# Attention stage: exponentials ahead of the high copies, the difference ahead of the low parts

## The chip, the cores and the metric

The kernel runs on one core of one Trainium2 chip. The metric is the device time of one launch in microseconds; the runs shown of the kernel before are three, with their median. A profile is one further execution; its times are taken from its own span.

## The reference, cut to what matters

One decoder layer is computed on a sequence of 1024 tokens of width 1024. The change lies in its differential causal attention (8 heads, two score maps per head, queries in blocks of 128 rows):

```python
sc = einsum('bhcqd,bhckd->bhcqk', q_blk, kt)      # c: the two maps
sc = where(causal, sc, -inf)
p = softmax(sc, axis=-1)
p_diff = p[:, :, 0] - lam * p[:, :, 1]
o = einsum('bhqk,bhkv->bhqv', p_diff, vt)
o = rms_norm(o, subln_g) * (1.0 - lambda_init)
```

Before it stand an RMS norm and the input projection, behind it the gates, the convolution and pooling branches, the output projection and the feed-forward part.

## The kernel before, in words

TensorE multiplies in a reduced 32-bit format, so that every operand is kept as two parts: a high part (ScalarE's copy into that format) and a low part (VectorE's subtraction of the high part from the original). A product is three passes: high by high, high by low, low by high.

The attention runs head by head, each head in 8 steps, one for each block of 128 query rows; step i has (i + 1) blocks of 128 keys. Heads and steps are counted from 0. Heads 1 to 6 run in a hardware loop of three turns with two heads each. While head h is worked on, TensorE also computes the projection of the next head's keys and queries (kt, qt), a quarter or so in each step, through one PSUM bank, and ScalarE and VectorE evacuate it in steps 1, 3, 5 and 7. In step 7 VectorE's half of that evacuation (line 1639) is put inside the difference, between its scale (line 1649) and its long instruction (line 1653): this is the argument `ahead`.

The order of each engine's work is written out in its own `step_of`; semaphores join them.

- **TensorE**, step i: scores(i) (line 2431; they wait until the exponentials of step i-1 have read the same banks), transposition of difference(i-1) (line 2339), a part of the next projection (line 2415), the values product of step i-2 (lines 2453 and 2455), the transposition of the output row y of step i-4 (line 2339, from y_row), then scores(i+1). Difference(i-1) goes through PSUM bank TB[0] for its first four blocks and TB[1] for those from the fifth on; the y transposition goes through TB[1]. Before it writes a bank, `transpose_rows` waits until everything transposed into that bank so far has been evacuated:

```python
def transpose_rows(b, src, blocks=4):
    wait_for(pe, tr_free[b], tr[b].at())
    ...
def y_transposed(i):
    pe.wait_ge(y_ready, t.at(-3))
    transpose_rows(1, y_row[:, i % 2, :], 1)
```

- **VectorE**, step i: mask of the diagonal block (line 1660), two maxima (line 1663), y row of step i-3 (line 1671, waits for a scale that GpSimd works out), low part of the transposed difference(i-1) (line 1550, tile pt; it signals tr_free), difference(i) (lines 1648, 1649, 1653; waits for both exponentials), projection halves and weight splits, the sum of the values product of step i-2 (line 1678), low part of y of step i-4 (line 1550, tile y_out).
- **ScalarE**, step i: high part of the transposed difference(i-1) (line 951, tile pt; waits for its transposition), the two exponentials (line 1072; each waits for its maximum), weight splits, the projection's half, then small work of steps i-2 and i-4.

GpSimd works out the y rows' scale and issues part of the DMAs; SyncE loads the weights, two buffers ahead, once their splits are done.

Of the kernel before, what the change touches and what calls it, by code (L numbers as in the profile page):

```python
# [58 lines left out]
def wait_for(eng, sem, value):  # L59

    if not isinstance(value, int) or value > 0:
        eng.wait_ge(sem, value)
# [10 lines left out]
def build(nc, x, g_pre_mix, w_in, b_gate, lambda_q1, lambda_k1, lambda_q2, lambda_k2, subln_g,  # L73
# [9 lines left out]
    TT = S // P  # L83
# [19 lines left out]
    with ctx:  # L103
# [841 lines left out]
        def _(act):  # L945
# [17 lines left out]
            def split_ring(free):  # L963
                split(ring[:, r.slot(2), HH, :], free=free)
                r.next()
# [5 lines left out]
            def transposed_hi(b, dst, blocks=4):  # L971
                wait_apart(act, act_passed, tr_done[b], tr[b].at(1))
                copy(dst, ps[:, TB[b], 0:P * blocks].rearrange("p (k t) -> p k t", t=P)).then_inc(tr_hi, 1)
                tr[b].next()
# [54 lines left out]
            def proj_hi_of(par, which, half, first=False):  # L1029

                act.wait_ge(proj_done, p.at(1))
                copy((kt, qt)[which][:, par, HH, HALF * half:HALF * (half + 1)], ps[:, proj_bank(first, half), :],
                     scale=(1.0, HD ** -0.5)[which]).then_inc(proj_hi, 1)
                p.next()

            def raw_gates(which, half):

                act.wait_ge(proj_done, p.at(1))
                copy(gates_raw[:, which, HALF * half:HALF * (half + 1)], ps[:, PROJ_BANK, :]).then_inc(proj_lo, 1)
                p.next()  # L1040

            def first_gates():

                act.wait_ge(diff_ready, HEADS * TT)
                act.wait_ge(small_landed, 16 * 5)

                act.wait_ge(proj_lo, p.at())
                for m in range(2):
                    act.activation(merged[:, m, :], gates_raw[:, m, :], ACT.Sigmoid, bias=bias_g[:, m:m + 1])\
                        .then_inc(gates_first, 1)  # L1050
# [15 lines left out]
            def exps(i, c):  # L1066

                w = P * (i + 1)
                act.wait_ge(max_ready, t.at() * 2 + (c + 1))

                wait_for(act, diff_ready, t.at(-1))
                act.activation(e_t[:, i % 2, c, 0:w],  # L1072
                               ps[:, 2 * c:2 * c + 2, :].rearrange("p a b -> p (a b)")[:, 0:w], ACT.Exp,
                               bias=neg_max[:, i % 2, c:c + 1], accum_out=sums[:, i % 4, c:c + 1])\
                    .then_inc(exp_done, 1)

            def take_u_lo(i):

                act.wait_ge(pv_done, t.at(-1))

                wait_for(act, u_ready, t.at(-2))
                copy(u_lo[:, :], ps[:, U_BANK, HV:2 * HV]).then_inc(u_lo_ready, 1)
# [11 lines left out]
            def y_hi(par, i):  # L1094

                if i == 0:

                    heads_out.next()
                    act.wait_ge(y_free, heads_out.at())
                transposed_hi(1, y_out[:, par, HH, P * i:P * (i + 1)].rearrange("p (k t) -> p k t", t=P), 1)  # L1100

            def step_of(par, i, lag=0, first=False, last=False):

                if lag < 2 and not (first and i < 1):

                    wait_for(act, pv_done, t.at(-2))
                    before = (i - 1) % TT
                    for b in range(before // 4 + 1):
                        blocks = min(4, before + 1 - 4 * b)
                        transposed_hi(b, pt[:, before % 2, HH, 4 * b:4 * b + blocks, :], blocks)  # L1110
                if not lag:
                    exps(i, 0)
                    exps(i, 1)
                if lag == 1:
                    split_ring((proj_done, p.at()))
                    first_gates()
                if not lag:
                    if i == 1:
                        split_weights(1, par)
                    if i == 2 and not last:  # L1120
                        split_weights(0, par)
                    if i == 6 and last:
                        split_ring((proj_done, p.at()))
                    if i % 2 == 1:
                        if last:
                            raw_gates(i // 4, i // 2 % 2)
                        else:
                            proj_hi_of(1 - par, i // 4, i // 2 % 2)
                if lag < 3 and not (first and i < 2):
                    take_u_lo((i - 2) % TT)  # L1130
                if not (first and i < 4):
                    y_hi(par if i >= 4 else 1 - par, (i - 4) % TT)
                if lag < 3 and not (first and i < 2):
                    square_o((i - 2) % TT)
                t.next()

            def split_weights(which, par):

                split(proj_weights(which, par, HH), free=(proj_done, p.at()))
                r.next()  # L1140
# [363 lines left out]
            for g in range(4, STEPS):  # L1504
# [9 lines left out]
                if g >= 5 * FC + 4 and g % 2 == 1 and (g - 5 * FC - 4) // 2 < 4:  # L1514
                    i = (g - 5 * FC - 4) // 2
# [6 lines left out]
                if 6 * FC + 4 <= g < 6 * FC + 8:  # L1522
                    i = g - 6 * FC - 4
# [13 lines left out]
        def _(dve):  # L1537
# [98 lines left out]
            def proj_lo_of(par, which, half, first=False):  # L1636
                dve.wait_ge(proj_hi, p.at(1))
                buf, s = (kt, qt)[which], slice(HALF * half, HALF * (half + 1))
                dve.scalar_tensor_tensor(buf[:, par, LL, s], ps[:, proj_bank(first, half), :], (1.0, HD ** -0.5)[which],
                                         buf[:, par, HH, s].bitcast(F32), ALU.mult, ALU.subtract)\  # L1640
                    .then_inc(proj_lo, 1)
                p.next()

            def difference(i, ahead=None):

                w, s, b = P * (i + 1), i % 4, i % 2
                dve.wait_ge(exp_done, t.at(1) * 2)
                did(dve.reciprocal(rsums[:, s, :], sums[:, s, :]))
                did(dve.tensor_scalar(d_scale[:, b:b + 1], sums[:, s, 0:1], rsums[:, s, 1:2], neg_lam[:, :],
                                      ALU.mult, ALU.mult))  # L1650
                if ahead:
                    ahead()
                dve.scalar_tensor_tensor(diff[:, b, 0:w], e_t[:, b, 1, 0:w], d_scale[:, b:b + 1],  # L1653
                                         e_t[:, b, 0, 0:w], ALU.mult, ALU.add).then_inc(diff_ready, 1)
# [12 lines left out]
            def y_of(i):  # L1667

                dve.wait_ge(o_scaled, t.at(-2))

                dve.scalar_tensor_tensor(y_row[:, i % 2, :], u_row[:, i % 2, :],
                                         o_scale[:, i % 2:i % 2 + 1], g_sub[:, :], ALU.mult, ALU.mult)\
                    .then_inc(y_ready, 1)
# [9 lines left out]
            def step_of(par, i, lag=0, first=False, last=False):  # L1683
                if not lag:
                    masked(i)
                    maximum(i, 0)
                    maximum(i, 1)
                if lag < 4 and not (first and i < 3):
                    y_of((i - 3) % TT)
                if lag < 2 and not (first and i < 1):  # L1690
                    before = (i - 1) % TT
                    for b in range(before // 4 + 1):
                        blocks = min(4, before + 1 - 4 * b)
                        transposed_lo(b, lambda s: pt[:, before % 2, s, 4 * b:4 * b + blocks, :], blocks)
                if not lag:
                    freed_first = i == TT - 1 and not last
                    difference(i, (lambda: proj_lo_of(1 - par, 1, 1)) if freed_first else None)
                if lag == 1:
                    split_next()
                if not lag:  # L1700
                    if i == 2 and not last:
                        split_weights(0, par)
                    if i == 6 and last:
                        split_next()
                    if i % 2 == 1 and not last and not freed_first:
                        proj_lo_of(1 - par, i // 4, i // 2 % 2)
                    if i == 1:
                        split_weights(1, par)
                if lag < 3 and not (first and i < 2):
                    sum_u((i - 2) % TT)  # L1710
                if not (first and i < 4):
                    y_lo(par if i >= 4 else 1 - par, (i - 4) % TT)
                t.next()
# [1064 lines left out]
```

## Time and profile before

| | us |
|---|---|
| median of 3 runs | 1774.13 |
| lowest, highest | 1773.9, 1774.43 |
| profiled execution, its time | 1773.49 |
| its span, first to last instruction | 1771.9 |

The attention's first scores start at 126.17 us of the span, its last head's at 434.01, and the last transposed difference at 479.83. Times in the rows are microseconds from the span's start; a matmul's end is modelled, and an instruction's modelled end can lie a little behind the start of the next one on its engine. A bracket at a row's end is the time that the engine sat idle ahead of it, and what ended that.

### The profile page before, as it was taken

What the parts mean: (1) busy time and instruction counts of PE and PEld (TensorE: products, weight loads), DVE (VectorE), ACT (ScalarE), POOL (GpSimd) and SP (SyncE); (2) the same over time, 40 slices, a digit from 0 to 9 for tenths busy, and PEclk for the clock granted to TensorE, in tenths of its full rate; (3) what the DMA queues carried; (4) which work ended last, traced back from release to release, by engine and by line L of the source; (5) the groups of instructions that cost most, each with busy time, mean ns of one, the idle gap of its engine ahead of it and who ended that gap; (6) DMA issues with size and microseconds to landing.
All of it is one profiled execution on the core that took longest, in us unless ns stands there. A gap on an engine that the chain in (4) does not pass through costs nothing.

```text
span 1771.9 us, 25048 instructions
## 1 busy us (share of the span) xinstructions
PE 1761.2 (99%) x8509; PEld 1456.7 (82%) x8509; DVE 1145.9 (65%) x1851; ACT 735.2 (41%) x1478; POOL 253.0 (14%) x559
## 2 busy tenths in 40 slices
PE   9999999999999999999999999999999999999998
PEld 7888888888888888888888888888888888888886
DVE  5328989899885764441465655776665655567676
ACT  5316666666743333442231123343333333344553
POOL 3221222222120001112100102101010100000011
PEclk9999999999999999999999999999999999999999
DMA  7321222222132213327735712223322322673443
GB/s 243 142 84 49 72 73 71 72 71 72 58 144 90 77 65 106 120 82 256 244 107 166 249 60 95 95 95 121 111 104 101 121 89 90 233 282 95 147 143 126
DMA packets 139115, 213.69 MB, mean 121 GB/s; under 512 B 7618, under 2 KB 95170, under 8 KB 138003
## 3 DMA queue, kind: packets, MB, share of 16 engines
q1 hardware_dynamic: 110240, 108.54, 19.4%
q0 software_dynamic: 28784, 104.04, 16.0%
q8 instruction: 46, 0.75, 0.2%
q14 instruction: 43, 0.34, 0.1%
q10 hardware_dynamic: 2, 0.00, 0.0%
HBM read 150.17 MB, written 62.39 MB: 120 GB/s over the span
## 4 chain that ended last, share of the span: by engine, by line
PE 97%; DVE 1%; issue 0%; ACT 0%; DMA 0%; POOL 0%; DVEq 0%; POOLq 0%; ACTq 0%
PE ps L2331 27%; PE ps L2665 22%; PE ps L2531 16%; PE ps L2721 12%; PE ps L2415 11%; PE ps L2431 3%; PE ps L2339 3%; PE ps L2453 2%; PE ps L2455 1%; DVE neg_max L1663 0%; DMA x_tile<-in_x_dram 0%; DVE ring L1550 0%; DVE pt L1550 0%; DVE ps L1660 0%; DVE diff L1653 0%
## 5 line engine op out<-in xcount | busy, mean ns | idle before, releaser
L2721 PE MATMUL ps<-d_op 128*128 128x512 f32 x924 | 210.3, 389 | 0.1
L2721 PEld LDWEIGHTS ps<-d_op 128*128 128x128 f32 x924 | 173.3, 188 | 36.8 <-DVE d_op L1550 0.5
L2665 PE MATMUL ps<-s_op,t_op_T 128*128 128x512 f32 x720 | 169.9, 389 | 0.0
L2415 PE MATMUL ps<-xn,ring 128*128 128x512 f32 x672 | 167.0, 398 | 0.0
L2665 PEld LDWEIGHTS ps<-s_op,t_op_T 128*128 128x128 f32 x720 | 135.1, 188 | 28.1
L2415 PEld LDWEIGHTS ps<-xn,ring 128*128 128x128 f32 x672 | 122.5, 188 | 24.7 <-issue 0.2
L2531 PE MATMUL ps<-s_op,x_op_T 128*128 128x512 f32 x540 | 127.4, 389 | 0.0
L2531 PEld LDWEIGHTS ps<-s_op,x_op_T 128*128 128x128 f32 x540 | 101.4, 188 | 21.0
L2665 PE MATMUL ps<-hn,t_op_B 128*128 128x512 f32 x480 | 115.1, 389 | 0.0
L2665 PEld LDWEIGHTS ps<-hn,t_op_B 128*128 128x128 f32 x480 | 90.1, 188 | 18.7
L1072 ACT ACTIVATE e_t<-ps,neg_max 128x256 f32<-128x256 f32 (+7 forms) x128 | 94.1, 740 | 16.6 <-DVE neg_max L1663 15.1
L1550 DVE TENSOR_TENSOR t_op_B<-pair,t_op_B 128x512 fp32r<-128x512 f32 x60 | 41.4, 690 | 90.6 <-ACT t_op_B L951 90.6
L951 ACT ACTIVATE d_op<-rf_pieces 128x512 fp32r<-128x512 f32 x87 | 53.8, 629 | 106.6 <-PE ps L2721 101.1
L1550 DVE TENSOR_TENSOR d_op<-rf_pieces,d_op 128x512 fp32r<-128x512 f32 x87 | 59.3, 692 | 59.9 <-ACT d_op L951 59.9
L1663 DVE TENSOR_REDUCE neg_max<-ps 128x1 f32<-128x256 f32 (+7 forms) x128 | 91.0, 753 | 2.2
L2331 PE MATMUL ps<-w_v,xn 128*128 128x512 f32 x384 | 89.9, 393 | 0.0
L2331 PE MATMUL ps<-w_o,ring 128*128 128x512 f32 x384 | 89.0, 391 | 0.0
L2331 PE MATMUL ps<-xn,ring 128*128 128x512 f32 x384 | 88.7, 391 | 0.0
L2331 PE MATMUL ps<-ya,ring 128*128 128x512 f32 x384 | 87.8, 389 | 0.0
L1550 DVE TENSOR_TENSOR ring<-raw,ring 128x1024 fp32r<-128x1024 f32 x42 | 51.3, 1220 | 54.8 <-ACT ring L951 54.8
L2531 PE MATMUL ps<-xn,x_op_B 128*128 128x512 f32 x360 | 86.3, 389 | 0.0
L2331 PEld LDWEIGHTS ps<-ya,ring 128*128 128x128 f32 x384 | 72.1, 188 | 14.9
(270 smaller groups left out, 3395.3 us busy)
## 6 DMA issues: line engine op xcount, KB each, us to landing
pair<-in_w_gate_up_dram SPq DMA_DIRECT2D x20, 1024.0 KB, 5.3
rf_pieces<-s_scratch SPq DMA_DIRECT2D x74, 256.0 KB, 2.6
x_pair<-in_w_in_dram SPq DMA_DIRECT2D x15, 1024.0 KB, 6.3
raw<-in_w_in_dram SPq DMA_DIRECT2D x28, 512.0 KB, 4.0
s_scratch<-gated_ff POOLq DMA_DIRECT2D x40, 256.0 KB, 2.5
gate_in<-gate_scratch POOLq DMA_DIRECT2D x18, 512.0 KB, 3.6
v_scratch<-v_out POOLq DMA_DIRECT2D x32, 256.0 KB, 2.6
vh<-v_scratch POOLq DMA_DIRECT2D x16, 512.0 KB, 5.3
```

The source lines that it names most:

```text
L951: return act.activation(dst, src, ACT.Copy, **kw)
L1072: act.activation(e_t[:, i % 2, c, 0:w], ps[:, 2 * c:2 * c + 2, :].rearrange("p a b -> p (a b)")[:, 0:w], ACT.Exp, bias=neg_max[:, i % 2, c ...
L1550: return dve.tensor_tensor(dst, src, hi.bitcast(F32), ALU.subtract)
L1663: dve.tensor_reduce(neg_max[:, i % 2, c:c + 1], ps[:, 2 * c:2 * c + 2, :].rearrange("p a b -> p (a b)")[:, 0:P * (i + 1)], AX_X, ALU.max, ...
L2331: last = pe.matmul(ps[:, bank, :], lhs, rhs, start=i == 0, stop=i == len(pairs) - 1)
L2339: last = pe.transpose(ps[:, TB[b], P * k:P * (k + 1)], src[:, P * k:P * (k + 1)], ident[:, :])
L2415: last = pe.matmul(ps[:, proj_bank(first, half), :], proj_weights(which, par, a)[:, P * k:P * (k + 1)], xn[:, b, k, HALF * half:HALF * (ha ...
L2431: last = pe.matmul(ps[:, 2 * c + chunk, 0:w], qt[rows, par, a, P * i:P * (i + 1)], kt[rows, par, b, HALF * chunk:HALF * chunk + w], start= ...
L2453: pe.matmul(ps[:, U_BANK, 0:2 * HV], pt[:, i % 2, HH, k, :], vh[:, par, :, k, :], start=k == 0, stop=k == i, skip_group_check=True)
L2531: last = pe.matmul(ps[:, bank, :], x_op[name][:, a, k, :], block(b, k), start=opens and (k, a, b) == (0, HH, HH), stop=(k, a, b) == (3, LL ...
L2665: last = pe.matmul(ps[:, bank, :], t_op[name][:, a, k, :], block(b, k), start=opens and (k, a, b) == (0, HH, HH), stop=(k, a, b) == (3, LL ...
L2721: last = pe.matmul(ps[:, DOWN_BANKS[product][i], :], d_op[:, g % 4, a, P * i:P * (i + 1)], d_op[:, g % 4, 2 + b, :], start=opens and (a, b ...
```

## The change

In each step ScalarE takes its two exponentials ahead of the high copy of the transposed difference of the step before, and VectorE computes the new difference ahead of the low part of the transposed difference of the step before. No instruction is added or taken away, and TensorE's, GpSimd's and SyncE's programs stay as they are.

```diff
@@ scalar engine, step_of
             def step_of(par, i, lag=0, first=False, last=False):
 
+                if not lag:
+                    exps(i, 0)
+                    exps(i, 1)
                 if lag < 2 and not (first and i < 1):
 
                     wait_for(act, pv_done, t.at(-2))
...
                         transposed_hi(b, pt[:, before % 2, HH, 4 * b:4 * b + blocks, :], blocks)
-                if not lag:
-                    exps(i, 0)
-                    exps(i, 1)
                 if lag == 1:
@@ vector engine, step_of
                 if lag < 4 and not (first and i < 3):
                     y_of((i - 3) % TT)
+                if not lag:
+                    freed_first = i == TT - 1 and not last
+                    difference(i, (lambda: proj_lo_of(1 - par, 1, 1)) if freed_first else None)
                 if lag < 2 and not (first and i < 1):
                     before = (i - 1) % TT
                     for b in range(before // 4 + 1):
                         blocks = min(4, before + 1 - 4 * b)
                         transposed_lo(b, lambda s: pt[:, before % 2, s, 4 * b:4 * b + blocks, :], blocks)
-                if not lag:
-                    freed_first = i == TT - 1 and not last
-                    difference(i, (lambda: proj_lo_of(1 - par, 1, 1)) if freed_first else None)
                 if lag == 1:
```

## Rows read from the trace of the kernel before

**Rows 1.** The page: busy time, share of the span and instructions of each engine.
```profile
PE 1761.2 (99%) x8509; PEld 1456.7 (82%) x8509; DVE 1145.9 (65%) x1851; ACT 735.2 (41%) x1478; POOL 253.0 (14%) x559
```

**Rows 2.** Windows: the attention; stretch, length, then engines' busy time, granted clock, DMA.
```profile
126.00:480.00 354.00, 352.64 (x2240) 292.26 (x2239) 316.27 (x706) 230.68 (x644) 74.49 (x204) 1.00 0.21 66
```

**Rows 3.** Timeline of TensorE, head 4 into head 5: start, duration, engine, line, operation.
```profile
322.22 0.65 PE L2339 MATMUL ps<-ident,diff 128*128 128x128 f32 x4
...
331.86 0.28 PE L2339 MATMUL ps<-ident,y_row 128*128 128x128 f32 x1
332.07 1.49 PE L2431 MATMUL ps<-kt,qt 64*128 64x512 f32 x12
...
338.07 0.29 PE L2339 MATMUL ps<-ident,y_row 128*128 128x128 f32 x1
338.29 1.66 PE L2431 MATMUL ps<-kt,qt 64*128 64x512 f32 x12
...
344.79 0.29 PE L2339 MATMUL ps<-ident,y_row 128*128 128x128 f32 x1
345.01 0.55 PE L2431 MATMUL ps<-kt,qt 64*128 64x128 f32 x6
346.98 1.03 PE L2339 MATMUL ps<-ident,diff 128*128 128x128 f32 x8
...
350.97 0.33 PE L2339 MATMUL ps<-ident,y_row 128*128 128x128 f32 x1
```

**Rows 4.** Timeline of VectorE, head 4, steps 3 to 7; same columns.
```profile
320.16 0.55 DVE L1550 TENSOR_TENSOR pt<-ps,pt 128x384 fp32r<-128x384 f32 x1
...
321.30 0.75 DVE L1653 SCALAR_TENSOR_TENSOR diff<-e_t,d_scale 128x512 f32<-128x512 f32 x1
321.97 0.68 DVE L1639 SCALAR_TENSOR_TENSOR kt<-ps,kt 128x512 fp32r<-128x512 f32 x1
...
325.15 0.68 DVE L1550 TENSOR_TENSOR pt<-ps,pt 128x512 fp32r<-128x512 f32 x1
...
327.75 0.43 DVE L1660 TENSOR_TENSOR ps<-ps,mask 128x256 f32<-128x256 f32 x1
...
330.21 0.88 DVE L1550 TENSOR_TENSOR pt<-ps,pt 128x512 fp32r<-128x512 f32 x2
...
332.56 0.68 DVE L1639 SCALAR_TENSOR_TENSOR qt<-ps,qt 128x512 fp32r<-128x512 f32 x1
...
333.61 0.43 DVE L1660 TENSOR_TENSOR ps<-ps,mask 128x256 f32<-128x256 f32 x1
...
336.34 1.01 DVE L1550 TENSOR_TENSOR pt<-ps,pt 128x512 fp32r<-128x512 f32 x2
...
338.91 0.28 DVE L1678 TENSOR_TENSOR u_row<-ps,u_lo 128x128 f32<-128x128 f32 x1
...
339.99 0.43 DVE L1660 TENSOR_TENSOR ps<-ps,mask 128x256 f32<-128x256 f32 x1 [0.60 <-PE ps L2431]
...
342.99 1.15 DVE L1550 TENSOR_TENSOR pt<-ps,pt 128x512 fp32r<-128x512 f32 x2
...
344.70 0.69 DVE L1639 SCALAR_TENSOR_TENSOR qt<-ps,qt 128x512 fp32r<-128x512 f32 x1
...
346.50 0.29 DVE L1678 TENSOR_TENSOR u_row<-ps,u_lo 128x128 f32<-128x128 f32 x1
```

**Rows 5.** Groups of ScalarE, 150 to 560 us: busy, mean ns, idle before, releasers.
```profile
L1072 ACT ACTIVATE e_t<-ps,neg_max 128x768 f32<-128x768 f32 (+7 forms) x118 | 88.4, 754 | 12.4 <-DVE neg_max L1663 10.9
```

**Rows 6.** Timeline of ScalarE, head 4, step 7: the high copies, then the projection's half.
```profile
340.66 0.98 ACT L951 ACTIVATE pt<-ps 128x512 fp32r<-128x512 f32 x2 [0.94 <-PE ps L2339]
...
343.96 0.59 ACT L951 ACTIVATE qt<-ps 128x512 fp32r<-128x512 f32 x1
```

**Rows 7.** Timeline of VectorE and TensorE, last head: masking of step 5, last y transposition.
```profile
461.01 0.43 DVE L1660 TENSOR_TENSOR ps<-ps,mask 128x256 f32<-128x256 f32 x1 [0.54 <-PE ps L2431]
...
478.32 0.28 PE L2339 MATMUL ps<-ident,y_row 128*128 128x128 f32 x1
```

## The prediction

> Steps and heads are counted from 0; "high(i)" is ScalarE's copy of the transposed difference of step i, "low(i)" VectorE's subtraction that follows it, S_i the start of the scores of step i on TensorE. High(i) and low(i) run in step i+1, the y transposition of step i in step i+4.
>
> **What bounds the kernel now.** I read the page's busy shares first, then the stage in which the change lies, then one head of it engine by engine. TensorE is busy 99% of the span, and in the attention (126 to 480 us) it is busy for 352.64 of 354.00 us at a granted clock of 1.00; VectorE has 316.27 us there, 89% [rows 1, 2]. So TensorE sets the pace, and at most 1.4 us of its idle time can be won back. The question is how much slack the chain that feeds TensorE has. The order in which TensorE takes its work in step i is: scores(i), transposition of difference(i-1), a part of the next head's projection, values(i-2), the y transposition of step i-4, scores(i+1). It takes matmuls in that written order, so whatever holds the y transposition holds the next scores.
>
> What holds it: transpose_rows waits until its PSUM bank has been evacuated. The y transposition uses bank 1 of the two, and from the difference of step 4 on (more than four blocks) so does the transposed difference of the same TensorE step. In steps 5, 6, 7 and in step 0 of the next head the y transposition therefore waits for low(i-1), the very instruction that VectorE now does last. In head 4, low(4) starts at 330.21 and takes 0.88, so it ends at 331.09, and the y transposition starts at 331.86: 0.77 us of slack. For low(5) it is 337.35 against 338.07 (0.72), for low(6) 344.14 against 344.79 (0.65) [rows 3, 4]. These three slacks are small, and the change has to be paid out of them.
>
> **ScalarE's part: exponentials ahead of the high parts.** Nothing is added; two instructions pass one or two copies. What could be won is an earlier end of the exponentials, but they mostly start when VectorE's maximum arrives: of the 12.4 us that ScalarE idled before them in 150 to 560 us, 10.9 ended with neg_max [rows 5]. The high copies sit in the time in which VectorE reduces, and I take the gain as 0 (bounds: 0, and the 0.98 us of the widest copy rowed, high(6), if the exponentials queued wholly behind it [rows 6]). What it costs: the copies now come behind the exponentials, and behind them the next projection's evacuation. In steps 1, 3 and 5 that has cover, since VectorE still has difference and low to do. In step 7 it has none: there the difference is written with that projection's low half between its two parts (`ahead`). ScalarE's qt copy starts at 343.96, right after the exponentials, and VectorE's half follows at 344.70. With high(6) (0.98, of which some 0.10 overlaps) between, both come 0.88 later [rows 4, 6]. No DMA is issued by what moves. VectorE's weight splits come about a microsecond later and with them SyncE's reloads of the raw ring, a buffer used steps later: 0.
>
> **VectorE's part: difference ahead of low.** VectorE waits for the exponentials where it used to do low(i-1). Because low(i-1) just filled that wait, the difference does not start earlier; low(i-1) is added behind it. Queued behind the waiting reciprocal are difference(i), low(i-1), the projection's low half, the sum of the values and the next masking; TensorE waits for the first two. I build head 4 step by step on the start times of rows 3 and 4.
> - Steps 1 to 4. VectorE gets later by the lows that no longer fit: 0.47 for low(2) in step 3 and 0.60 for low(3) in step 4, each its duration (0.55, 0.68) less the 0.08 by which the next instruction starts ahead of its end (difference(3) ends at 322.05, the next starts at 321.97) [rows 4]. For low(0) and low(1) in steps 1 and 2 I take 0.47 together: they are 128 and 256 wide, low(2) has 384; between 0 (VectorE waits for GpSimd there too) and twice that. The transposition of difference(3) now needs low(2): it starts at 322.05 - 0.08 + 0.55 + 0.47 + 0.05 = 323.04 instead of 322.22. The 0.05 is the hand-over between engines (scores end at 339.95, the masking that waits for them starts at 339.99) [rows 3, 4]. The masking of step 5 moves from 327.75 to 327.75 + 0.47 + 0.47 + 0.60 = 329.29.
> - Step 5. From the masking to the end of the difference takes 332.56 - 327.75 = 4.81, then low(4) 0.88: 334.98. Hand-over 0.05, y transposition to scores 0.22: S_6 at 335.25 instead of 332.07, that is 3.18 later.
> - Step 6. S_6 to masking 1.54, masking to the end of the difference 338.91 - 333.61 = 5.30, low(5) 1.01, hand-over and y transposition 0.27: 8.12 where it was 6.22. S_7 at 343.37, 5.08 late.
> - Step 7. S_7 to masking 1.70, masking to the projection's half 344.70 - 339.99 = 4.71, the 0.88 from above, from there to the end of the difference 346.50 - 344.70 = 1.80, low(6) 1.15, and 0.27: 10.51 where it was 6.72. S_0 of the next head at 353.88 instead of 345.01: **8.87 late**.
> - Step 0 has low(7) too, but its difference is one block wide and TensorE has 5.96 us from S_0 to the y transposition. Its transposition of difference(7) ends 3.00 after S_0 (346.98 + 1.03); a high and a low as long as those of step 7 behind it, in full series, end at 3.00 + 0.98 + 1.15 = 5.13 [rows 3, 4, 6]. So I take 0 there, up to 1 us where a turn of the loop holds VectorE, and nothing is caught up, since TensorE cannot run faster than before.
>
> In these steps TensorE and VectorE no longer overlap: TensorE waits for low, VectorE for the scores behind it.
>
> **The sum.** Seven heads at 8.9 give 62. The last head has no projection half and VectorE had slack in it: its masking of step 5 stays at 461.01, so S_6 is 461.01 + 4.81 + 0.88 + 0.27 = 466.97, S_7 475.09, and its last y transposition comes at S_7 + 1.70 + 5.82 + 1.15 + 0.05 = 483.81 instead of 478.32 [rows 7]: 5.5 (5.82 is 346.50 - 339.99 less the half's 0.69 [rows 4]). Behind it no moved instruction is left. Together 62.1 + 5.5 = 67.6 us. The profiled execution took 1773.49 us (span 1771.9), 0.6 under the median of 1774.13; with the sum 1841.1 to 1841.7. I forecast **1841 us**. Its own bounds: without the 0.47 of steps 1 and 2 seven heads lose 3.3, without the 0.88 they lose 6.2, so 1832; with twice the first, and the microsecond of step 0 in seven heads, 1852.
>
> **The rivals.**
> - *The clock falls in the new gap.* In step 7 TensorE would be through at about S_7 + 6.50 (where the y transposition stands now) and wait until S_7 + 10.29: 3.8 us idle, once a head, beside 1.8 and 1.9 in steps 5 and 6. All rows of the attention are at 1.00, the level of 2.4 GHz, and none contains such an idle time [rows 2]. If the granted clock came back at 1.2 GHz, the work of step 0 (6 us, TensorE bound) would run at half speed for part of it: half the step costs 3.0 us a head, 7 x 3.0 = 21, thus 1862; the whole step 42, thus 1883. The Trainium skill (TensorE: Matmul & The Clock Gate, section "HAM oscillation — how this bites in real kernels") tells of a kernel whose matmuls wait in every turn of a loop and restart at half clock each time; by it this rival would be the case. No row here shows it either way. Against it: between two such gaps TensorE has 44 us of work with gaps of under 2 us. Chance 0.12.
> - *VectorE alone becomes the bound.* If the y transposition did not hold the scores, the cost would be what VectorE's queue grows by: 0.47 + 0.47 + 0.60 + 0.80 + 0.93 + 1.07 + 0.88 = 5.2 a head, less its wait of 0.60 for the scores of step 7 [rows 4], 4.6 x 7 and some 3 for the last: 1809. For it: VectorE at 89%. Against it: the bank's wait stands in the code. Chance 0.05.
> - *Not slower: the earlier exponentials pay for it.* Place: step 7, where high(6) ends at 341.64 [rows 6], 1.65 after the masking began. If the exponentials really queue behind the copies, and would end earlier by more than the low takes (1.15 in step 7), the difference and the low both end no later than now, every slack of 0.65 to 0.77 stays, and TensorE remains full. The most that this gives is its idle 1.4 us, 1772.7. Against it: the waits for neg_max [rows 5]. That the slacks hide all of it belongs here too: 1774. Chance 0.08.
>
> **How the numbers follow.** Forecast 0.75, clock 0.12, VectorE alone 0.05, not slower 0.08. The time is the forecast's, 1841. The range runs from 1826 to 1866: it takes in the forecast's bounds with a margin for the heads whose rows do not stand here, and the clock rival up to half a step; it leaves out the last two and the upper part of the clock. A change under 0.2% (3.5 us) cannot be told from none. The not-slower case ends almost wholly inside that: faster 0.02, same 0.06, slower 0.92.
>
> **What would show it.** Right: TensorE idle before the y transposition (L2339, y_row) in steps 5, 6 and 7 of each head, ended by VectorE's pt (L1550), longest in step 7 at about 3.8 us; the head's period 53 us instead of 44; VectorE idle before the reciprocal (ended by the exponentials) and before the masking (ended by the scores) grown by several us a head; TensorE's busy share near 95%. Wrong: the y transposition not waiting, or exponentials that begin visibly earlier after neg_max; an attention that ends near 480. The clock rival shows in the granted clock of step 0.

## The result, and the profile after

| | before | after |
|---|---|---|
| median, us | 1774.13 | 1858.24 |
| lowest, highest | 1773.9, 1774.43 | 1857.37, 1859.67 |
| profiled span | 1771.9 | 1856.7 |

The change makes the kernel slower: ratio 1.0475, 95% interval 1.0464 to 1.0486, 84 us more. The forecast was 1841 (67.6 us more), its range 1826 to 1866. Direction, mechanism and most of the size are as forecast; 17 us came from elsewhere, and most of those from the rival that had a chance of 0.12.

Page of the kernel after: busy time, share of the span and instructions; then the granted clock in 40 slices. These answer to [rows 1].

```profile
PE 1790.1 (96%) x8509; PEld 1475.6 (79%) x8509; DVE 1150.1 (62%) x1851; ACT 729.0 (39%) x1478; POOL 252.3 (14%) x559
...
PEclk9998999989999999999999999999999999999999
```

TensorE has the same 8509 matmuls and is now busy for 96% instead of 99% of a longer span, and two slices of the clock show 8 instead of 9: it has come down somewhere.

Who waited for whom in the attention (120 to 580 us) of the kernel after, by engine, longest first: total us, times, longest.

```profile
PE ps L2339 <- DVE pt L1550: 56.0, 38, 3.5
...
DVE rsums L1648 <- ACT e_t L1072: 36.9, 50, 1.0
DVE ps L1660 <- PE ps L2431: 17.6, 19, 2.1
...
ACT e_t L1072 <- DVE neg_max L1663: 87.9, 64, 3.8
```

TensorE's transpositions (L2339) wait 56.0 us for VectorE's low (tile pt). VectorE waits 36.9 us for exponentials, where it used to do the low, and 17.6 us for scores. The exponentials themselves wait for the maximum, 64 times, once in each of the 64 steps, so they cannot start earlier. In step 7 they did not start earlier than before either: from the masking to the first exponential it is 1.73 us in both kernels (head 4 before, 339.99 to 341.72; head 2 after, 278.88 to 280.61). Only in step 0 inside a turn of the loop is it less, 0.79 us (head 2 after) instead of 1.78 (head 4 before).

Timeline of TensorE, kernel after, steps 3 to 7 of head 2 and step 0 of head 3 (all later fences from a timeline have the columns of [rows 3]):

```profile
250.40 0.96 PE L2431 MATMUL ps<-kt,qt 64*128 64x512 f32 x6
...
256.86 0.65 PE L2339 MATMUL ps<-ident,diff 128*128 128x128 f32 x4 [0.52 <-DVE pt L1550]
...
268.77 0.33 PE L2339 MATMUL ps<-ident,y_row 128*128 128x128 f32 x1 [1.62 <-DVE pt L1550]
269.03 1.49 PE L2431 MATMUL ps<-kt,qt 64*128 64x512 f32 x12
...
276.93 0.33 PE L2339 MATMUL ps<-ident,y_row 128*128 128x128 f32 x1 [1.74 <-DVE pt L1550]
277.19 1.65 PE L2431 MATMUL ps<-kt,qt 64*128 64x512 f32 x12
...
287.34 0.48 PE L2339 MATMUL ps<-ident,y_row 128*128 128x128 f32 x1 [3.50 <-DVE pt L1550]
287.95 0.90 PE L2431 MATMUL ps<-kt,qt 64*128 64x128 f32 x6
...
295.76 0.29 PE L2339 MATMUL ps<-ident,y_row 128*128 128x128 f32 x1
295.98 0.63 PE L2431 MATMUL ps<-kt,qt 64*128 64x256 f32 x6
```

These answer to [rows 3]. The three y transpositions that followed their values product without a pause now wait 1.62, 1.74 and 3.50 us, each for low, and the scores stand right behind them. From S_3 to S_6 it is 269.03 - 250.40 = 18.63 (forecast 335.25 - 316.40 = 18.85), from S_6 to S_7 8.16 (forecast 8.12), from S_7 to S_0 10.76 (forecast 10.51). The page "TensorE: Matmul & The Clock Gate" of the Trainium skill (section "Step-by-step: what each phase is for") says that matmuls keep their program order and only weight loads are pulled ahead; the trace agrees: the scores at 287.95 did not pass the transposition that waited 3.50 us, though the exponentials they wait for had been done since 282.94, and the last half of their qt since 285.02 (both below).

What the forecast has at 0 is step 0. Windows of the kernel after: steps 1 to 6 of head 2, then step 7, then from the end of the wait to S_1; columns as in [rows 2].

```profile
240.74:277.19 36.45, 32.29 (x201) 26.25 (x200) 30.20 (x68) 21.26 (x62) 8.11 (x21) 1.00 0.28 88
277.19:287.34 10.15, 6.65 (x45) 5.47 (x44) 6.78 (x12) 4.52 (x11) 0.93 (x3) 0.91 0.00 0
287.34:295.98 8.64, 8.51 (x43) 7.04 (x43) 3.61 (x11) 2.46 (x10) 0.93 (x3) 0.71 0.01 3
```

Behind the wait of 3.50 us the granted clock is 0.71 on average, that is partly at 1.2 GHz, though TensorE is busy throughout, and this step 0 takes 295.98 - 287.95 = 8.03 us. In the kernel before step 0 took 6.0 to 6.3 us and the whole attention ran at 1.00 [rows 2]. Not all of the difference is the clock's: head 3 is the first of a turn of the loop, and e2 below has 7.27 us there with the clock up. Inside a turn the kernel after has 7.65 us (head 2), e2 6.02.

Step 7 on VectorE and then on ScalarE, kernel after, answering to [rows 4, 6]:

```profile
278.88 0.43 DVE L1660 TENSOR_TENSOR ps<-ps,mask 128x256 f32<-128x256 f32 x1 [0.90 <-PE ps L2431]
...
282.98 0.17 DVE L1648 RECIPROCAL rsums<-sums 128x2 f32<-128x2 f32 x1 [1.01 <-ACT e_t L1072]
...
284.33 0.69 DVE L1639 SCALAR_TENSOR_TENSOR qt<-ps,qt 128x512 fp32r<-128x512 f32 x1 [0.89 <-ACT qt L951]
284.94 1.27 DVE L1653 SCALAR_TENSOR_TENSOR diff<-e_t,d_scale 128x1024 f32<-128x1024 f32 x1
286.14 1.15 DVE L1550 TENSOR_TENSOR pt<-ps,pt 128x512 fp32r<-128x512 f32 x2
```

```profile
282.75 0.19 ACT L1072 ACTIVATION_READ_ACCUMULATOR e_t<-ps,neg_max 128x1 f32 x1
282.85 0.97 ACT L951 ACTIVATE pt<-ps 128x512 fp32r<-128x512 f32 x2
283.69 0.61 ACT L951 ACTIVATE qt<-ps 128x512 fp32r<-128x512 f32 x1
```

The projection's half inside the difference waits 0.89 us for ScalarE's qt copy, which stands behind the high copies. From masking to the half is 284.33 - 278.88 = 5.45, forecast 4.71 + 0.88 = 5.59: it comes 0.74 later than before, where the forecast had 0.88.

### The profile page after: what moved, and what is told of

It reads as the page before. It is cut to its first block, busy times and chain, and to the rows that moved or that the text cites. A ratio compares the mean times of both kernels' runs of the same rounds, so it can differ in the third digit from the quotient of the medians.

```text
span 1856.7 us, 25048 instructions
## 1 busy us (share of the span) xinstructions
PE 1790.1 (96%) x8509; PEld 1475.6 (79%) x8509; DVE 1150.1 (62%) x1851; ACT 729.0 (39%) x1478; POOL 252.3 (14%) x559
## 4 chain that ended last, share of the span: by engine, by line
PE 86%; DVE 7%; issue 4%; ACT 2%; DMA 0%; DVEq 0%; ACTq 0%; POOL 0%; POOLq 0%
PE ps L2331 26%; PE ps L2665 21%; PE ps L2531 15%; PE ps L2721 11%; PE ps L2415 6%; PE ps L2431 3%; PE ps L2339 2%; DVE neg_max L1663 2%; DVE pt L1550 2%; PE ps L2453 1%; DVE diff L1653 1%; ACT e_t L1072 1%; DVE ps L1660 1%; PE ps L2455 0%; DVE d_scale L1649 0%
## 5 line engine op out<-in xcount | busy, mean ns | idle before, releaser
L2721 PEld LDWEIGHTS ps<-d_op 128*128 128x128 f32 x924 | 173.3, 188 | 36.9 <-DVE d_op L1550 0.5
L2415 PE MATMUL ps<-xn,ring 128*128 128x512 f32 x672 | 173.8, 409 | 0.0
L2415 PEld LDWEIGHTS ps<-xn,ring 128*128 128x128 f32 x672 | 127.2, 196 | 26.4 <-DVE kt L1639 1.1
L2331 PE MATMUL ps<-xn,ring 128*128 128x512 f32 x384 | 88.7, 391 | 0.0
L2331 PEld LDWEIGHTS ps<-w_v,xn 128*128 128x128 f32 x384 | 72.3, 190 | 15.1 <-DVE xn L1550 0.3
```

Of the source, the lines that this page charges most:

```text
L2331: last = pe.matmul(ps[:, bank, :], lhs, rhs, start=i == 0, stop=i == len(pairs) - 1)
L2415: last = pe.matmul(ps[:, proj_bank(first, half), :], proj_weights(which, par, a)[:, P * k:P * (k + 1)], xn[:, b, k, HALF * half:HALF * (ha ...
L2721: last = pe.matmul(ps[:, DOWN_BANKS[product][i], :], d_op[:, g % 4, a, P * i:P * (i + 1)], d_op[:, g % 4, 2 + b, :], start=opens and (a, b ...
```

## The experiments

The bank theory: low of bank 1 ends late, the y transposition and the scores behind it wait, and the clock falls in those waits. Its rival here: VectorE's longer queue is the loss by itself. Each time is the median of the runs of one comparison, the ratio is against the kernel before on the same chip.

**e1, the bank-1 parts put back ahead.** `highs(b)` and `lows(b)` are the high and low copies of one bank, otherwise unchanged.

```diff
 # scalar engine, step_of (after)
+                if moved and before >= 4:
+                    wait_for(act, pv_done, t.at(-2))
+                    highs(1)
                 if not lag:
                     exps(i, 0)
                     exps(i, 1)
...
 # vector engine, step_of (after)
+                if moved and before >= 4:
+                    lows(1)
                 if not lag:
                     difference(i, ...)
                 if moved:
                     lows(0)
```

> The change, except that where a transposed difference has blocks in bank 1 (steps 5, 6, 7 and 0), its high and low of bank 1 go back ahead of the exponentials and of the difference; those of bank 0 stay behind. Bank theory (the y transposition is held by the low of bank 1, and the scores by it): the waits before the y transposition go, VectorE's longer queue is left; per head 0.47 + 0.47 + 0.60 in steps 1 to 4, about 0.60 in each of steps 5 to 0 and 0.47 for the projection's half, less 0.60 of slack, 3.2 to 3.8 us: 1797 to 1805 us. VectorE-alone theory (the loss is in VectorE's queue, the bank's wait does not matter): only the narrow second copies are put back, over half of the moved columns stay: above 1825 us.

Measured 1790.24 us, ratio 1.0093 (1.0076 to 1.0109). TensorE's waits of e1, 120 to 580 us (lines moved by the edit: L2351 are the transpositions):

```profile
PE ps L2351 <- DVE pt L1556: 6.5, 16, 0.6
PE ps L2427 <- DVE qt L1645: 2.5, 7, 0.4
PE ps L2351 <- DVE y_out L1556: 2.5, 8, 0.6
```

Four fifths of the loss (68 of 84 us) hang on the copies of bank 1, that is 128, 256 and 384 columns in steps 5 to 7 and 512 in step 0; the waits for pt go from 56.0 to 6.5 us, none over 0.6 and none of them before a y transposition. The clock's part of the loss is gone with them: e1 runs at a mean granted clock of 0.999, the change at 0.984. The time is under the 1797 to 1805 of the bank theory: what is left of VectorE's longer queue costs 16 us, 2.0 a head, not 3.2 to 3.8. The rival's 1825 and more is out.

**e2, the idle time filled.** The whole change, with useless transpositions in TensorE's program just ahead of the y transposition.

```diff
+                if i >= 5:
+                    pe.wait_ge(exp_done, t.at(1) * 2)
+                    for _ in range({5: 12, 6: 13, 7: 28}[i]):
+                        pe.transpose(ps[:, 0, 0:P], ident[:, :], ident[:, :])
                 if not (first and i < 4):
                     y_transposed((i - 4) % TT)
```

> The whole change, and TensorE does 12, 13 and 28 transpositions of the identity in steps 5, 6 and 7 (into a scores bank, once the exponentials have read it), in the idle time before the y transposition; they are work of no use that should fit the gap. Clock theory (what is above the forecast of 1841 is TensorE at 1.2 GHz behind the longest gap): granted clock back near 1.00, step 0 back from about 8 us to 6.0, 1840 to 1845 us. If the clock costs nothing and the sum was too low elsewhere: 1858 us or a little more.

Measured 1842.87 us, ratio 1.0389 (1.0371 to 1.0406): more work, 15.4 us less time than the change alone. Timeline of TensorE, head 2 of e2, around its step 0, then windows of the same stretches as above (steps 1 to 6, step 7, from the end of the wait to S_1, here of heads 2 and 3):

```profile
228.82 0.33 PE L2339 MATMUL ps<-ident,y_row 128*128 128x128 f32 x1 [0.44 <-DVE pt L1550]
229.08 0.55 PE L2431 MATMUL ps<-kt,qt 64*128 64x128 f32 x6
...
235.10 0.62 PE L2431 MATMUL ps<-kt,qt 64*128 64x256 f32 x6
```

```profile
235.10:271.53 36.43, 35.07 (x225) 28.83 (x224) 30.20 (x68) 21.23 (x62) 8.08 (x21) 1.00 0.28 88
271.53:281.68 10.15, 9.71 (x72) 8.48 (x71) 6.78 (x12) 4.51 (x11) 0.93 (x3) 1.00 0.00 0
281.68:289.56 7.88, 6.55 (x42) 5.46 (x42) 3.80 (x12) 2.71 (x10) 0.93 (x3) 1.00 0.01 3
```

The clock stays at 1.00, steps 1 to 7 last as long as in the change (36.43 and 10.15 against 36.45 and 10.15), and a step 0 inside a turn of the loop is back at 235.10 - 229.08 = 6.02. So the 15.4 us are the clock's, and the waits' own cost is 69 us, against the 67.6 summed. In the last head the 28 transpositions outlast the wait: from S_7 to the y transposition e2 takes 9.55 us, e6 below, with 20 of them, 8.81. Some 0.7 of the 69 us is therefore the filling.

**e3, VectorE's part alone.** The difference's block moves, ScalarE's order stays that of the kernel before (the second half of the change's diff alone).

> VectorE's part alone: difference ahead of low; ScalarE as before, high copies ahead of the exponentials. Bank theory: the same holds of the y transposition in steps 5 and 6; in step 7 the projection's half comes 0.88 us earlier, so 8.0 us a head instead of 8.9, and the gap there is 2.6 instead of 3.5: 1835 us with the clock up, to 1851 if it falls all the same. VectorE-alone theory: 0.9 a head less than the whole change, 1852.

Measured 1861.14 us, ratio 1.049 (1.0473 to 1.0508). This missed both: a part of the change costs no less than the whole. What VectorE waited for in e3 (120 to 580 us), then ScalarE and VectorE in step 0 of its head 2:

```profile
DVE rsums L1648 <- ACT e_t L1072: 61.4, 56, 4.6
```

```profile
237.66 1.17 ACT L951 ACTIVATE pt<-ps 128x512 fp32r<-128x512 f32 x2 [3.30 <-PE ps L2339]
238.72 0.36 ACT L1072 ACTIVATE e_t<-ps,neg_max 128x128 f32<-128x128 f32 x1
```

```profile
239.56 0.17 DVE L1648 RECIPROCAL rsums<-sums 128x2 f32<-128x2 f32 x1 [3.51 <-ACT e_t L1072]
```

TensorE transposes difference(7) some 2 to 3 us after S_0, in the kernel before too (346.98 to 348.01, S_0 at 345.01), and later here, with the clock down. In ScalarE's old order the exponentials wait behind the high copies for it (3.30 us), the difference on VectorE waits for the exponentials (3.51 us), and low(7) now comes behind that difference, so that it holds the y transposition in step 0 too (0.61 us in head 2). ScalarE's half of the change avoids that.

**e4, ScalarE's part alone** (the first half of the diff).

> ScalarE's part alone: exponentials ahead of the high copies; VectorE as before, low ahead of difference, so that its low waits for the exponentials and then for the high copy. By the bank theory the lows end 1.3 to 1.6 us later against slacks of 0.65 to 0.77, and VectorE's queue grows by high and low in each step, 0.8 in step 3 to 1.6 in step 7, about 6 us a head: 1812 to 1825 us, with the wait of TensorE mostly for the difference and none long enough for the clock. If the earlier exponentials were worth something: 1774 or less.

Measured 1825.38 us, ratio 1.0288 (1.0271 to 1.0305), 0.4 above what the bank theory gave. TensorE's waits of e4:

```profile
PE ps L2339 <- DVE pt L1550: 19.8, 25, 1.1
PE ps L2339 <- DVE diff L1653: 13.4, 16, 1.0
```

Two details were expected otherwise. The waits are mostly for pt, not for the difference. And the clock fell, though no wait is over 1.1 us: the runs' mean granted clock is 0.995 to 0.997, and step 0 of head 2 ran at 0.79 and took 8.10 us (6.47 in head 4, at 1.00); the last two y transpositions ahead of it had waited 0.84 and 0.83 us.

Neither half helps: alone, ScalarE's half costs 51 us, VectorE's 87, together they cost 84.

**e5, e3 with the idle time filled** (e2's lines, 12, 13 and 20 transpositions).

> VectorE's part alone, with transpositions of the identity in TensorE's idle time (12, 13 and 20 in steps 5, 6 and 7), so that the clock is out of the comparison with the whole change filled in the same way (1842.9). Step-0 theory (with ScalarE's old order the exponentials of step 0 queue behind the high copies of the step before, which wait for a transposition that TensorE only does 2 to 3 us after the scores; low(7) then ends about 6.8 us after S_0 instead of 5.1, and the y transposition there waits too): 0.88 a head won in step 7, some 1.0 lost in step 0, 1842 to 1846 us. If ScalarE's order is worth nothing in step 0, as the forecast had it: 1835 to 1838.

Measured 1841.75 us, ratio 1.038 (1.0363 to 1.0397), 19.4 us under e3, and about the same as e2 (1842.87). With the clock up VectorE's half alone loses in step 0 (229.16 to 236.05: 6.89 instead of 6.02) what it saves in step 7 (272.51 to 282.52: 10.01 instead of 10.76). So ScalarE's order is worth about nothing over a head, for two reasons of opposite sign. The time is just under the interval given for the step-0 theory, whose size I had put a little too high.

**e6, the projection's half first.** The whole change, filled (12, 13, 20), and in step 7 ScalarE's `proj_hi_of(1 - par, 1, 1)` moved from behind the high copies to right behind the exponentials.

> The whole change, but in step 7 ScalarE evacuates the projection's last half ahead of the high copies, and TensorE's idle time filled with 12, 13 and 20 transpositions of the identity. If the projection's half inside the difference costs 0.88 us in each of seven heads, as the forecast has it: 6.2 us under the 1842.9 of the filled whole change, 1836 to 1838 us. If the half is not on the path: 1843.

Measured 1837.24 us, ratio 1.0356 (1.0339 to 1.0374): 5.6 us under e2, where 0.88 in seven heads gives 6.2. But e2 had 28 transpositions in step 7, which cost the 0.7 of the last head. In the rows step 7 is 0.71 to 0.87 shorter than in e2 in each of heads 0 to 6, 5.3 us together. So the term is real and on the path, 0.76 a head rather than 0.88.

**e7 and e8, the change by steps.** Both engines take the new order only where a condition on i holds (ScalarE's lines are shown, VectorE's difference moves by the same condition):

```diff
+                early = 1 <= i <= 4          # e8: i == 0 or i >= 5
+                if early and not lag:
+                    exps(i, 0)
+                    exps(i, 1)
...
-                if not lag:
+                if not early and not lag:
                     exps(i, 0)
                     exps(i, 1)
```

> The change in steps 1 to 4 of each head alone, the old order in steps 5, 6, 7 and 0. Bank theory: no difference of more than four blocks meets the new order, so that only VectorE's lag is left, about 1.5 us by step 5, of which the slacks of 0.65 to 0.77 take up half: 0.8 to 0.9 us a head, 1779 to 1782 us. If every moved low costs its length: 1.5 to 1.6 a head, 1786.

Measured 1781.24 us, ratio 1.0042 (1.0027 to 1.0057): 7.1 us, 0.9 a head. Here the differences of four steps are moved, and no y transposition waits; what waits is the transposition of a difference in steps 4 and 5 (0.52 and 0.28 us in head 2).

> The change in steps 5, 6, 7 and 0 alone. Bank theory: the three waits before the y transposition stay almost whole, step 5 at 1.64 instead of 3.18 us behind the old start of step 6, then 1.90 and 3.79: 7.3 us a head in seven heads, 5.5 in the last, 57 together, and the clock falls behind the gap of step 7 as with the whole change (15 us): 1843 to 1849 us. If the loss went by the number of moved instructions, most of it would be gone.

Measured 1852.58 us, ratio 1.0446 (1.0429 to 1.0464), 3.6 us above the interval. TensorE's waits of e8, and two of its windows: step 6 of head 2, then 8.5 us from S_0 of head 3.

```profile
PE ps L2347 <- DVE pt L1554: 48.7, 24, 3.7
```

```profile
264.83:273.71 8.88, 7.99 (x42) 6.48 (x42) 6.27 (x13) 3.90 (x10) 1.56 (x4) 0.81 0.30 120
284.52:293.00 8.48, 8.48 (x45) 7.29 (x47) 3.47 (x11) 2.70 (x11) 0.93 (x3) 0.72 0.01 3
```

The clock is down in step 6 already (0.81), behind the wait of step 5 (1.48 us); I had counted only on the longest wait. The 24 waits, three in each of eight heads, add up to 48.7 us; e11 below separates them from the clock.

**e9 and e10, which wait brings the clock down.** e2 with the counts 0, 0, 28 and 12, 13, 0.

> The whole change, TensorE's idle time filled in step 7 alone (28 transpositions of the identity). If only the longest wait, that of step 7 (3.5 us), brings the clock down: 1843 to 1845, as with all three filled. If the waits of 1.6 and 1.7 us in steps 5 and 6 do it too: the granted clock stays under 0.995 and the time is 1846 to 1852 us.

Measured 1852.38 us, ratio 1.0445 (1.0427 to 1.0462), mean clock 0.993: the clock as expected if the shorter waits count, the time 0.4 us above that interval. Of the 9.5 us over e2, 3.2 have nothing to do with it: behind the attention, at 604.97 us, TensorE waits 3.2 us for VectorE's x_op_T, in no other run's profile.

> The whole change, TensorE's idle time filled in steps 5 and 6 alone (12 and 13). If only the wait of step 7 brings the clock down, nothing is won: 1856 to 1859 us. If each wait has a share: 1849 to 1855 us.

Measured 1853.62 us, ratio 1.0449 (1.0432 to 1.0467), mean clock 0.991. Timeline of TensorE and the window of step 0 of head 2 in e10:

```profile
230.84 0.33 PE L2339 MATMUL ps<-ident,y_row 128*128 128x128 f32 x1 [3.51 <-DVE pt L1550]
231.10 0.62 PE L2431 MATMUL ps<-kt,qt 64*128 64x128 f32 x6
...
238.65 0.62 PE L2431 MATMUL ps<-kt,qt 64*128 64x256 f32 x6
```

```profile
231.10:238.65 7.55, 7.55 (x43) 6.37 (x42) 3.46 (x10) 2.57 (x10) 0.93 (x3) 0.77 0.00 0
```

Behind the wait of step 7 the next head's step 0 is 7.55 us long instead of 6.02 here, and 7.54 to 7.57 in all seven heads (in e2 the heads at a turn of the loop had 7.27 and 7.56, so that these lose less); 10.7 us over e2 in all. But the waits of 1.6 to 1.7 us do it too, in some heads and not in others: in e9 step 7 ran at 0.85 to 0.86 in heads 0, 1 and 4, and there the useless transpositions, at the lower clock, outlast the wait; step 6 ran at 0.81 in head 5. From the first scores to the last transposition of an output row, e9 takes 4.9 us more than e2, e10 9.1 and the whole change 15.0, so the two parts nearly add up.

**e11, e8 filled** (12, 13, 28).

> The change in steps 5, 6, 7 and 0 alone, idle time filled (12, 13, 28). The forecast's terms without the lag of steps 1 to 4 are 7 x 7.3 + 5.5 = 57 us with the clock up: 1831 to 1834 us. If the 1852.6 of the unfilled kernel came from a term too small, not from the clock: above 1840.

Measured 1834.86 us, ratio 1.0342 (1.0325 to 1.0359): 60 us where the terms gave 57 (0.9 above the interval), and 17.7 under e8. The miss of e8 has two parts: the clock cost 17.7 or a little more where 15 was put in, and the terms were 2 to 3 us too small. Step 0 at the turns of the loop accounts for most of that: it takes 7.28 and 7.47 us in e11, where the kernel before has 6.29 and 6.22.

## Why the forecast came out as it did, point by point

- **What holds TensorE: right.** The y transposition waits for low of bank 1, the scores wait behind it. Shown by its waits, by e1 and by e7 against e8.
- **Steps 1 to 4: right in sum.** The 0.82 forecast for the transposition of difference(3) is what S_5 should be late; from S_3 to S_5 the kernel after takes 4.70 + 6.09 = 10.79 in head 2, where it was 9.99 in head 4 before. e7 gives 0.9 a head. VectorE's own lag was put a little too high: counted from S_1, the masking of step 5 comes 22.29 - 21.00 = 1.29 later, where 1.54 was added.
- **Steps 5 to 7: right.** Forecast 3.18 late by S_6, then 1.90 and 3.79; in head 2 of e2, with the clock up, steps 3 to 7 last 4.71, 6.09, 7.84, 8.16 and 10.76, against 4.65, 5.34, 5.68, 6.22 and 6.72 in head 4 before: 2.97, 1.94 and 4.04, in sum 8.95 for 8.87. The 1.8 us that the clock rival gives as idle in step 5 does not follow from the forecast's terms (3.18 less 0.82 is 2.36); the kernel after has 1.62 before the y transposition and 0.27 before the transposition of difference(4), a wait that the forecast did not have.
- **Step 0 at 0: off at the turns of the loop.** In e2 it lasts 6.02 inside a turn, but 7.27 and 7.56 in heads 3 and 5, where it was 6.29 and 6.22: there the y transposition waits 1.04 and 1.34 us for low(7). That is 2.3 us in all, inside the 1 us a head that the bounds had.
- **The sum: good to 2 us, in part by luck.** In e2 steps 1 to 7 of heads 0 to 6 lose 60.4 us (8.3 to 9.0 each) against 62.1, and step 0 loses 2.3 against 0; the two misses nearly cancel. The last head loses 6.5 against 5.5 up to the y transposition of its step 7, 0.7 of it the filling; the four transpositions of output rows behind that one follow as before (22.56 us in e2, 22.57 before).
- **The clock: the step that missed.** The forecast let TensorE stay at 2.4 GHz and put 0.12 on its falling. In the kernel after step 0 ran at 0.65 to 0.78 behind the step 7 of each of the seven heads, and in heads 0, 3, 4 and 6 step 7 itself at 0.80 to 0.84. This cost 15.4 of the 17 us that were missing (1858.24 - 1842.87). Its price was put at 3.0 us a head for half a step; measured, it is about 1.5 behind the wait of step 7 (e10), and 2.2 with what the two shorter waits bring. The time stayed inside the range because the range took in this rival's 1862, not because the forecast had the term. The argument against it, 44 us of work between two such gaps, did not hold: in e10 the waits of steps 5 and 6 are filled, and the clock is down to 0.77 over the step 0 behind every step 7 all the same. Nor were the gaps under 2 us harmless (e4, e8, e9). The sentence of the Trainium skill (TensorE: Matmul & The Clock Gate, section "HAM oscillation — how this bites in real kernels") that was set beside it holds here: 0.71 behind the wait, 1.00 when it is filled.
- **ScalarE's part: the cost nearly right, the gain missed in step 0.** The forecast had a gain of 0 and a cost of 0.88 a head. The cost is about 0.75 in step 7 (e6 and e5, each against e2). The gain is 0 in steps 1 to 7, where the first exponential starts as long after the masking as before, but in step 0 inside a turn ScalarE's order is worth 0.87 (e5 against e2). With the clock up its part therefore comes to about nothing. The time forecast did not suffer, as it had put step 0 at 0 for the change as a whole.
- **The rivals.** VectorE alone as the bound is out by the waits and by e1; its price of 4.6 a head was not tested, as e1, with 2.0, leaves only the parts of bank 0 moved. That the earlier exponentials pay is out by the 1.73 us of step 7 in both kernels.

## What to carry to other kernels

Before a producer's order is changed, ask of each consumer not only when it needs its own operand, but which buffer it writes to and who must have emptied that: here a small transposition that shared a PSUM bank, with 0.65 to 0.77 us of slack, held the main work behind it. On an engine that works strictly in order, the cost is the wait of the first blocked instruction, not the length of what was moved. And where an edit opens idle time on TensorE every turn, price the clock with it; filling the time with useless transpositions tells the wait from the clock in one run, if they fit the wait.

## What the runs showed of the hardware that was not expected

Waits under 2 us between dense stretches were enough to bring the granted clock down in some heads (0.81 over step 6 of e8's head 2 behind a wait of 1.48; 0.79 over step 0 of e4's head 2, with no wait over 1.1 in that kernel), though not in each (1.00 over steps 1 to 6 of head 2 of the kernel after, with a wait of 1.62 in them). The work behind them was slowed while TensorE was busy without a pause (8.48 of 8.48 us at 0.72). Added matmuls of no use made the kernel 15 us faster.
